# Token rows in plain column order, turned with a stride of four on TensorE

## The chip, the cores and the metric

The kernel runs on one core of one Trainium2 chip. The metric is the time of one execution on the device in microseconds (us); of the kernel before there are three, with a median of 3474.45 us (3469.91 to 3478.14). A fourth execution was recorded by the hardware profiler, and all rows below are from it. The engines are named as in the profile: PE is TensorE's matmuls, PEld its loads of the stationary operand (LDWEIGHTS), DVE is VectorE, ACT is ScalarE, POOL is GpSimd, SP is SyncE, which here only issues transfers.

## The reference, cut to what matters

The program computes two layers of a diffusion backbone on 512 latent and 256 context tokens of 1024 columns. Layer 0 mixes tokens by retention, layer 1 by latent attention. After each mixer comes a mixture of experts, and only that part is touched:

```python
f_l_in = modulate(rmsnorm(x, norm_ffn[i]), sh_fl, sc_fl)        # h * (1 + scale) + shift
def moe_ffn(h, router_w, router_bias, w_gu, w_down, sh_gu, sh_down):
    s = jax.nn.sigmoid((h @ router_w).astype(jnp.float32))       # 64 experts, 8 picked per token
    ...
    gu = lax.ragged_dot(h[tok], w_gu, sizes)                     # tok: tokens sorted by expert
    g, u = jnp.split(gu, 2, axis=-1)
    y = lax.ragged_dot(jax.nn.silu(g) * u, w_down, sizes)
```

Layer 0 sends 768 tokens through it, layer 1 the 512 latent ones. Each token goes to 8 of 64 experts; a shared expert is computed beside them. All data are fp32.

## The kernel before, in words

A stage of the kernel is a block of per-engine programs, and between two stages all engines meet at a barrier. Inside a stage each engine runs its instructions in the written order and waits on semaphores; nothing reorders them. The stages of one expert layer are: the norm (`norm_modulate`, L225), the router with the shared expert (`route`, L911), the loop over expert blocks (`experts`, L1181) and, in layer 1, the combination of the experts' results (`combine`, L1494); in layer 0 the combination is part of the next mixer.

**The norm** takes tiles of 128 tokens, six in layer 0 and four in layer 1, one token per partition and 1024 columns along it. For each tile DVE multiplies by the token's inverse root and by the scale (L316), then adds the shift (L321), and signals `h_ready`. PE then turns the tile in eight transposes of 128 x 128 (L339) into PSUM, and ACT copies that to `hT` (L289), which the router's matmuls read. SP stores each tile of `h` to DRAM (L271) as soon as it is ready, for the experts to gather rows from. `h` and the PSUM tile are double-buffered: from the third tile on, DVE waits until the tile two back is turned (`h_turned`) and stored (`h_out`). At the end of the stage SP waits for its stores.

The weights of the experts lie in DRAM so that one partition reads a stretch of whole rows: within each half of 512 model columns, partition p holds rows 4p to 4p + 3. A matmul number k of a half therefore contracts over columns k, 4 + k, 8 + k and so on, every fourth one, and the transposed tokens have to match. Before the change the add at L321 puts the columns into that order: it reads `scaled_x`, a separate tile, in plain order and writes column 4p + k of a half to place 128k + p, that is with a step of 128 elements between neighbours. The rows in DRAM have this order too, and PE transposes 128 neighbouring columns at a time. With `by_row` set, DVE also waits for its own add before it goes on.

**The expert loop.** Picks are sorted by expert into blocks of at most 128 rows, each for one expert; the loop handles two blocks per turn. For each block SP loads the expert's weights in three transfers of 1 MB, two halves of gate and up (`raw_gu`, L1252) and one of down (`raw_down`, L1258), each as soon as DVE is done with the buffer of two blocks back. ACT rounds each to fp32r (L1390, L1394), DVE subtracts to get the rest (L1448, L1452), and PE multiplies in three passes (hi x hi, lo x hi, hi x lo; L80 to L82) to get fp32 accuracy. POOL gathers the block's rows from DRAM (`rows`, L1285) and scatters the results `y` (L1297). PE's order in a turn is: transpose the rows of the block two ahead (`turn_rows`, L1330), transpose the product of this block (L1347, which waits for DVE's multiply at L1460), gate and up of the next block (24 matmuls of 512 columns), down of this block (12). ACT and DVE split the transposed rows into hi and lo (L1401, L1456).

In a transpose of this kernel the data are the stationary operand: PEld loads 128 columns of `rows` or `h`, and the 128 columns of the identity `ident` stream through. In the profile's rows `bank<-ident,rows` means just that: the streamed operand first, the loaded one second. Three further lines serve as measures below: L1100 is a DVE addition in the router whose two inputs are columns 0 and 1 of groups of eight, so it reads every eighth element; L1107 is one on plain tables; L1161 and L1460 are the same product of 256 columns, but L1460 writes it with a step of 128 elements.

Of the kernel before, what the change touches and what calls it, by code (L numbers as in the profile page):

```python
# [13 lines left out]
ALU = mybir.AluOpType  # L14
# [8 lines left out]
P = 128  # L23
D = 1024
KD = D // P
# [196 lines left out]

def norm_modulate(k, ident, layer, which, norm_w, mod_dram, tiles, x_sb, hT, hT_lo=None, x_dram=None, h_dram=None, prefetch=(), by_row=False):  # L225

    nc = k.nc
    n = len(tiles)
    t0 = tiles[0]
    streams = sorted({int(t >= TC) for t in tiles})
    with ExitStack() as ctx:
        gain = k.sb(ctx, "gain", [P, D])
        scale = k.sb(ctx, "scale", [P, 2, D])
        shift = k.sb(ctx, "shift", [P, 2, D])
        square = k.sb(ctx, "square", [P, D])
        ms = k.sb(ctx, "ms", [P, T])  # L240
        mse = k.sb(ctx, "mse", [P, T])
        root = k.sb(ctx, "root", [P, T])
        rinv = k.sb(ctx, "rinv", [P, T])
        h = k.sb(ctx, "h", [P, 2, D])
        scaled_x = k.sb(ctx, "scaled_x", [P, D]) if by_row else None
        turned = k.ps(ctx, "turned", [P, 2, D])
        x_in, scale_in, shift_in = [k.sem("ctx_in"), k.sem("x_in")], k.sem("scale_in"), k.sem("shift_in")
        squares, ms_ready, root_ready, rinv_ready = k.sem("squares"), k.sem("ms_ready"), k.sem("root_ready"), k.sem("rinv_ready")
        scale_ready, scaled, h_ready = k.sem("scale_ready"), k.sem("scaled"), k.sem("h_ready")
        h_turned, hT_ready, lo_ready = k.sem("h_turned"), k.sem("hT_ready"), k.sem("lo_ready")  # L250
        h_out, prefetched = [k.sem("h_out0"), k.sem("h_out1")], k.sem("prefetched")
        block = ctx.enter_context(nc.Block())

        @block.sync
        def _(sp):
            if x_dram is not None:
                sp.dma_start(x_sb[:, 0:TC], x_dram[0].rearrange("b (t p) d -> p (b t) d", p=P)).then_inc(x_in[0], 16)
                sp.dma_start(x_sb[:, TC:T], x_dram[1].rearrange("b (t p) d -> p (b t) d", p=P)).then_inc(x_in[1], 16)
            sp.dma_start(gain[:], norm_w.partition_broadcast(P)).then_inc(scale_in, 16)
            for s in streams:  # L260
                row = mod_dram[s, layer]
                sp.dma_start(scale[:, s], row[(which + 1) * D:(which + 2) * D].partition_broadcast(P)).then_inc(scale_in, 16)
            for s in streams:
                row = mod_dram[s, layer]
                sp.dma_start(shift[:, s], row[which * D:(which + 1) * D].partition_broadcast(P)).then_inc(shift_in, 16)
            for dst, src in prefetch:
                sp.dma_start(dst, src).then_inc(prefetched, 16)
            if h_dram is not None:
                for i, t in enumerate(tiles):
                    sp.wait_ge(h_ready, i + 1)  # L270
                    sp.dma_start(h_dram[i * P:(i + 1) * P, :], h[:, i % 2]).then_inc(h_out[i % 2], 16)  # L271
                for j in range(2):
                    sp.wait_ge(h_out[j], 16 * (n // 2))
            if prefetch:
                sp.wait_ge(prefetched, 16 * len(prefetch))

        @block.scalar
        def _(act):
            for i, t in enumerate(tiles):
                if x_dram is not None and t in (0, TC):  # L280
                    act.wait_ge(x_in[t // TC], 16)
                if i:
                    act.wait_ge(squares, i)
                act.activation(square[:], x_sb[:, t], ACT.Square, accum_out=ms[:, t:t + 1]).then_inc(squares, 1)
            act.wait_ge(ms_ready, 1)
            act.activation(root[:, t0:T], mse[:, t0:T], ACT.Sqrt).then_inc(root_ready, 1)
            for i, t in enumerate(tiles):
                act.wait_ge(h_turned, i + 1)
                act.activation(hT[:, :, i * P:(i + 1) * P], turned[:, i % 2].rearrange("p (k m) -> p k m", k=KD),  # L289
                               ACT.Copy).then_inc(hT_ready, 1)  # L290

        @block.vector
        def _(dve):
            def split(i):
                dve.wait_ge(hT_ready, i + 1)
                at = slice(i * P, (i + 1) * P)
                dve.tensor_tensor(hT_lo[:, :, at], turned[:, i % 2].rearrange("p (k m) -> p k m", k=KD), hT[:, :, at].bitcast(F32),
                                  ALU.subtract).then_inc(lo_ready, 1)

            dve.wait_ge(scale_in, 16 * (1 + len(streams)))  # L300
            for s in streams:
                dve.scalar_tensor_tensor(scale[:, s], scale[:, s], 1.0, gain[:], ALU.add, ALU.mult).then_inc(scale_ready, 1)
            dve.wait_ge(squares, n)
            dve.tensor_scalar(mse[:, t0:T], ms[:, t0:T], 1.0 / D, EPS, ALU.mult, ALU.add).then_inc(ms_ready, 1)
            dve.wait_ge(root_ready, 1)
            dve.reciprocal(rinv[:, t0:T], root[:, t0:T]).then_inc(rinv_ready, 1)
            dve.wait_ge(rinv_ready, 1)
            dve.wait_ge(scale_ready, len(streams))
            for i, t in enumerate(tiles):
                s = int(t >= TC)  # L310
                if i >= 2:
                    dve.wait_ge(h_turned, i - 1)
                    if h_dram is not None:
                        dve.wait_ge(h_out[i % 2], 16 * (i // 2))
                plain = scaled_x[:] if by_row else h[:, i % 2]
                dve.scalar_tensor_tensor(plain, x_sb[:, t], rinv[:, t:t + 1], scale[:, s], ALU.mult, ALU.mult).then_inc(scaled, 1)  # L316
                dve.wait_ge(scaled, i + 1)
                if i == 0:
                    dve.wait_ge(shift_in, 16 * len(streams))
                if by_row:  # L320
                    dve.tensor_tensor(h[:, i % 2].rearrange("q (s k p) -> q s p k", s=2, p=P), plain.rearrange("q (s p k) -> q s p k", s=2, p=P),  # L321
                                      shift[:, s].rearrange("q (s p k) -> q s p k", s=2, p=P), ALU.add).then_inc(h_ready, 1)
                else:
                    dve.tensor_tensor(plain, plain, shift[:, s], ALU.add).then_inc(h_ready, 1)
                if by_row:
                    dve.wait_ge(h_ready, i + 1)
                if hT_lo is not None and i:
                    split(i - 1)
            if hT_lo is not None:
                split(n - 1)  # L330

        @block.tensor
        def _(pe):
            for i in range(n):
                pe.wait_ge(h_ready, i + 1)
                if i >= 2:
                    pe.wait_ge(hT_ready if hT_lo is None else lo_ready, i - 1)
                for kk in range(KD):
                    mm = pe.transpose(turned[:, i % 2, kk * P:(kk + 1) * P], h[:, i % 2, kk * P:(kk + 1) * P], ident[:])  # L339
                mm.then_inc(h_turned, 1)  # L340


# [838 lines left out]
def experts(k, ident, layer, book, h_dram, y_dram):  # L1181
# [8 lines left out]
    HK = KD // 2  # L1190
    with ExitStack() as ctx:
# [13 lines left out]
        rows = k.sb(ctx, "rows", [P, 2, D])  # L1205
# [7 lines left out]
        turn_ps = bank[:, 0:2].rearrange("p b n -> p (b n)")  # L1213
# [13 lines left out]
        turned, xT_hi_ready, xT_ready, gu_done, silu_ready, prod_ready = (  # L1227
            k.sem(x) for x in ("turned", "xT_hi_ready", "xT_ready", "gu_done", "silu_ready", "prod_ready"))
# [93 lines left out]
        def _(pe):  # L1322
            last = last_pair(pe)

            def turn_rows(i, j, first=False):
                pe.wait_ge(rows_in[j], 16 * (i + 1))
                if not first:
                    pe.wait_ge(xT_ready, 2 * i + j)
                for kk in range(KD):
                    mm = pe.transpose(turn_ps[:, kk * P:(kk + 1) * P], rows[:, j, kk * P:(kk + 1) * P], ident[:])  # L1330
                mm.then_inc(turned, 1)

            def gate_up(i, j):
# [30 lines left out]
            for way in range(2):  # L1364
                mm = pe.transpose(small_ps[:, way * book.blocks:(way + 1) * book.blocks], table_f[:, way],
                                  ident[0:book.blocks, 0:book.blocks])
            mm.then_inc(table_turned, 1)
            turn_rows(0, 0, first=True)
            turn_rows(0, 1)
            gate_up(0, 0)  # L1370
# [968 lines left out]
```

## Time and profile before

| | |
|---|---|
| median of three runs | 3474.45 us |
| the profiled execution | 3477.34 us, span 3475.6 us |
| mean granted clock of TensorE | 0.918 of full speed |
| busy share of the span | PE 86%, PEld 66%, DVE 63%, ACT 45%, POOL 29% |
| transfers | 735.58 MB, mean 212 GB/s |

The span is the time from the first to the last instruction of the profiled execution; some 1.7 us lie around it. PE's busy time is not work at full speed: matmuls are pipelined, and the time of one contains its way through the array, so two that follow one another closely overlap in the records. How long PE needs for a series is read from the starts, or from the busy time of a merged row less that of one instruction. The granted clock is a share of 2.4 GHz; 0.50 is 1.2 GHz. "DMA share" is the mean busy share of the core's 16 DMA engines.

### The profile page before, as it was taken

The page shows a single profiled execution, that of the slowest core. Times are in us where ns is not written, and L with a number is a line of the kernel's source. Part 1 is how long each engine was busy: PE and PEld are TensorE (multiplying, and loading weights), DVE is VectorE, ACT ScalarE, POOL GpSimd, SP SyncE. Part 2 cuts the span into 40 slices and gives each one's busy share as a digit, 9 for nine tenths or more (in the row PEclk, how much of TensorE's full clock was granted, in tenths as well). Part 3 has the DMA queues.
Part 4 walks back from the last instruction along what each step waited for, and adds up shares of the span by engine and source line. Part 5 has one row for each costly group of instructions (what it writes and reads, how often), then busy time and mean ns, then how long its engine had stood idle before and what let it go on. Part 6 is the DMA issues. An engine that isn't in the chain of part 4 may idle for free. (4 is left out here: it accounts for less than half of the span.)

```text
span 3475.6 us, 43337 instructions
## 1 busy us (share of the span) xinstructions
PE 2978.3 (86%) x14791; PEld 2281.3 (66%) x14791; DVE 2192.5 (63%) x2426; ACT 1580.0 (45%) x1773; POOL 1001.0 (29%) x832
## 2 busy tenths in 40 slices
PE   6999989999887959999999926868887599999992
PEld 2987969879576538877777724324454488777781
DVE  3553645537343459888888858232235599888896
ACT  2222222212221138877887822123321488878881
POOL 0000000000000334565555614023202334556550
PEclk7999999999998879999999967878887799999996
DMA  4441523314052159999999963100012699999995
GB/s 178 131 125 50 161 74 98 113 49 146 25 190 80 63 213 391 392 371 387 394 380 385 386 277 130 52 5 0 0 55 90 254 388 375 360 374 377 360 353 232
DMA packets 204211, 735.58 MB, mean 212 GB/s; under 512 B 37412, under 2 KB 84726, under 8 KB 144966
## 3 DMA queue, kind: packets, MB, share of 16 engines
q1 hardware_dynamic: 142184, 631.18, 49.0%
q0 software_dynamic: 45888, 87.37, 6.6%
q10 hardware_dynamic: 16032, 15.57, 1.3%
q8 instruction: 71, 1.16, 0.1%
q14 instruction: 36, 0.29, 0.0%
HBM read 711.59 MB, written 89.51 MB: 230 GB/s over the span
## 5 line engine op out<-in xcount | busy, mean ns | idle before, releaser
L1448 DVE TENSOR_TENSOR gu_lo<-raw_gu,gu_hi 128x2048 fp32r<-128x2048 f32 x288 | 659.9, 2292 | 115.9 <-ACT gu_hi L1390 114.5
L1390 ACT ACTIVATE gu_hi<-raw_gu 128x2048 fp32r<-128x2048 f32 x288 | 552.0, 1917 | 262.4 <-DMA raw_gu<-in_exp_w_gu 262.0
L80 PE MATMUL bank<-gu_hi,xT_hi 128*128 128x512 f32 x1152 | 468.0, 406 | 6.1 <-DVE gu_lo L1448 6.1
L80 PE MATMUL bank<-w_hi,hT_hi 128*128 128x256 f32 x1536 | 444.1, 289 | 17.7 <-issue 10.4
L82 PE MATMUL bank<-gu_hi,xT_lo 128*128 128x512 f32 x1152 | 456.0, 396 | 0.0
L81 PE MATMUL bank<-gu_lo,xT_hi 128*128 128x512 f32 x1152 | 454.8, 395 | 0.0
L82 PE MATMUL bank<-w_hi,hT_lo 128*128 128x256 f32 x1536 | 438.0, 285 | 0.0
L81 PE MATMUL bank<-w_lo,hT_hi 128*128 128x256 f32 x1536 | 435.2, 283 | 0.0
L1285 POOL DMA_INDIRECT rows<-h,from_row x144 | 329.9, 2291 | 123.2 <-POOL from_row L1282 122.3
L1452 DVE TENSOR_TENSOR down_lo<-raw_down,down_hi 128x2048 fp32r<-128x2048 f32 x144 | 330.2, 2293 | 37.6 <-ACT down_hi L1394 24.9
L1297 POOL DMA_INDIRECT y<-y,to_row x144 | 189.6, 1317 | 550.2 <-ACT y L1414 514.6
L80 PEld LDWEIGHTS bank<-w_hi,hT_hi 128*128 128x128 f32 x1536 | 293.4, 191 | 36.0 <-issue 28.4
L81 PEld LDWEIGHTS bank<-w_lo,hT_hi 128*128 128x128 f32 x1536 | 295.6, 192 | 0.0
L82 PEld LDWEIGHTS bank<-w_hi,hT_lo 128*128 128x128 f32 x1536 | 291.9, 190 | 0.0
L1394 ACT ACTIVATE down_hi<-raw_down 128x2048 fp32r<-128x2048 f32 x144 | 277.4, 1926 | 0.9 <-DMA raw_down<-in_exp_w_down 0.7
L80 PEld LDWEIGHTS bank<-gu_hi,xT_hi 128*128 128x128 f32 x1152 | 217.9, 189 | 52.0 <-DVE gu_lo L1448 7.6
L82 PEld LDWEIGHTS bank<-gu_hi,xT_lo 128*128 128x128 f32 x1152 | 217.7, 189 | 50.5
L81 PEld LDWEIGHTS bank<-gu_lo,xT_hi 128*128 128x128 f32 x1152 | 218.4, 190 | 44.2
L80 PE MATMUL bank<-down_hi,prodT_hi 128*128 128x512 f32 x576 | 226.7, 394 | 3.4 <-DVE prodT_lo L1465 3.4
L82 PE MATMUL bank<-down_hi,prodT_lo 128*128 128x512 f32 x576 | 227.1, 394 | 0.0
L81 PE MATMUL bank<-down_lo,prodT_hi 128*128 128x512 f32 x576 | 226.3, 393 | 0.0
L1293 POOL COPY to_row<-row_of 128x1 uint32 (+1 forms) x144 | 208.9, 1451 | 0.1
(309 smaller groups left out, 4889.7 us busy)
## 6 DMA issues: line engine op xcount, KB each, us to landing
raw_gu<-in_exp_w_gu SPq DMA_DIRECT2D x288, 1024.0 KB, 15.3
raw_down<-in_exp_w_down SPq DMA_DIRECT2D x144, 1024.0 KB, 14.8
ada<-in_ada_w SPq DMA_DIRECT2D x80, 512.0 KB, 3.7
picked<-y SPq DMA_DIRECT2D x20, 2048.0 KB, 13.5
w<-in_ret_w_in SPq DMA_DIRECT2D x32, 1024.0 KB, 5.8
ada<-in_ada_w SPq DMA_DIRECT2D x4, 2048.0 KB, 18.7
raw_wo<-in_ret_w_o SPq DMA_DIRECT2D x8, 1024.0 KB, 5.0
oT<-oT ACTq DMA_DIRECT2D x24, 256.0 KB, 2.6
```

The lines of the kernel that those rows point to most:

```text
L80: pe.matmul(out, hi, w_hi, start=first, stop=False)
L81: pe.matmul(out, hi, w_lo, start=False, stop=False)
L82: return pe.matmul(out, lo, w_hi, start=False, stop=final)
L1285: pool.indirect_dma_start(rows[:, j], None, h_dram, bass.IndirectOffsetOnAxis(ap=from_row[:, j:j + 1], axis=0), bounds_check=h_dram.shape[ ...
L1293: pool.tensor_copy(to_row[:, j:j + 1], row_of[:, 1, bass.ds(b, 1)]).then_inc(to_ready, 1)
L1297: pool.indirect_dma_start(y_dram, bass.IndirectOffsetOnAxis(ap=to_row[:, j:j + 1], axis=0), y[:, j], None, bounds_check=book.picks - 1, oo ...
L1390: act.activation(gu_hi[:, j, s * HK:(s + 1) * HK], raw_gu[:, j, s], ACT.Copy).then_inc(gu_hi_ready[s], 1)
L1394: act.activation(down_hi[:, j], raw_down[:, j], ACT.Copy).then_inc(down_hi_ready, 1)
L1448: dve.tensor_tensor(gu_lo[:, j, at], raw_gu[:, j, s], gu_hi[:, j, at].bitcast(F32), ALU.subtract).then_inc(gu_ready[s], 1)
L1452: dve.tensor_tensor(down_lo[:, j], raw_down[:, j], down_hi[:, j].bitcast(F32), ALU.subtract).then_inc(down_ready, 1)
```

## The change

The add of the shift writes in place and in plain column order; the separate tile `scaled_x` and the wait of DVE for its own add are gone. The rows in DRAM are thus in plain order as well. PE picks the columns instead: where it transposed 128 neighbouring columns it now loads every fourth of 512, a step of 4 fp32 elements, both in the norm (L339) and in the expert loop (L1330). The results `hT`, `xT_hi` and `xT_lo` have the same contents in the same order as before. No instruction is added to a loop and none is removed.

```diff
+HK = KD // 2
+
+
+def by_rows(x):
+    return x.rearrange("q (s p k) -> q s k p", s=2, p=P)
...
-        scaled_x = k.sb(ctx, "scaled_x", [P, D]) if by_row else None
...
-                plain = scaled_x[:] if by_row else h[:, i % 2]
+                plain = h[:, i % 2]
                 dve.scalar_tensor_tensor(plain, x_sb[:, t], rinv[:, t:t + 1], scale[:, s], ALU.mult, ALU.mult).then_inc(scaled, 1)
...
-                if by_row:
-                    dve.tensor_tensor(h[:, i % 2].rearrange("q (s k p) -> q s p k", s=2, p=P), plain.rearrange("q (s p k) -> q s p k", s=2, p=P),
-                                      shift[:, s].rearrange("q (s p k) -> q s p k", s=2, p=P), ALU.add).then_inc(h_ready, 1)
-                else:
-                    dve.tensor_tensor(plain, plain, shift[:, s], ALU.add).then_inc(h_ready, 1)
-                if by_row:
-                    dve.wait_ge(h_ready, i + 1)
+                dve.tensor_tensor(plain, plain, shift[:, s], ALU.add).then_inc(h_ready, 1)
...
-                    mm = pe.transpose(turned[:, i % 2, kk * P:(kk + 1) * P], h[:, i % 2, kk * P:(kk + 1) * P], ident[:])
+                    cols = by_rows(h[:, i % 2])[:, kk // HK, kk % HK] if by_row else h[:, i % 2, kk * P:(kk + 1) * P]
+                    mm = pe.transpose(turned[:, i % 2, kk * P:(kk + 1) * P], cols, ident[:])
...
-                    mm = pe.transpose(turn_ps[:, kk * P:(kk + 1) * P], rows[:, j, kk * P:(kk + 1) * P], ident[:])
+                    mm = pe.transpose(turn_ps[:, kk * P:(kk + 1) * P], by_rows(rows[:, j])[:, kk // HK, kk % HK], ident[:])
```

## Rows read from the trace of the kernel before

**Rows 1.** The page, part 1: busy time, share of the span, instructions.

```profile
PE 2978.3 (86%) x14791; PEld 2281.3 (66%) x14791; DVE 2192.5 (63%) x2426; ACT 1580.0 (45%) x1773; POOL 1001.0 (29%) x832
```

**Rows 2.** Windows of the expert loops, busy us and count for `rows`; clock, DMA share, GB/s.

```profile
1289.60:1429.70 140.10, 15.51 (x121) 13.98 (x121) 0.00 (x0) 19.43 (x15) 1.00 0.98 388
1429.70:2000.50 570.80, 59.09 (x456) 53.17 (x456) 0.00 (x0) 154.47 (x56) 1.00 1.00 383
2756.66:2956.02 199.36, 21.74 (x168) 19.63 (x168) 0.00 (x0) 27.55 (x21) 1.00 0.99 376
2956.02:3384.90 428.88, 44.55 (x344) 40.17 (x344) 0.00 (x0) 118.09 (x42) 1.00 0.98 366
```

**Rows 3.** Waits, 1429.7 to 2000.5: us in total, times, longest.

```profile
ACT gu_hi L1390 <- DMA raw_gu<-in_exp_w_gu: 108.9, 110, 1.8
...
PEld bank L1347 <- DVE prod L1460: 35.8, 48, 1.2
```

**Rows 4.** Waits, 1289.6 to 1429.7.

```profile
ACT gu_hi L1390 <- DMA raw_gu<-in_exp_w_gu: 3.9, 6, 1.2
```

**Rows 5.** Timeline of layer 0's norm: start us, us, instruction, count.

```profile
1120.96 1.28 DVE L316 SCALAR_TENSOR_TENSOR scaled_x<-x,rinv,scale 128x1024 f32<-128x1024 f32 x1
...
1120.98 1.97 PE L339 MATMUL turned<-ident,h 128*128 128x128 f32 x8 [1.34 <-DVE h L321]
1122.28 1.95 DVE L321 TENSOR_TENSOR h<-scaled_x,shift 128x1024 f32<-128x1024 f32 x1
1122.99 1.02 ACT L289 ACTIVATE hT<-turned 128x1024 f32<-128x1024 f32 x1 [2.28 <-PE turned L339]
1124.26 1.28 DVE L316 SCALAR_TENSOR_TENSOR scaled_x<-x,rinv,scale 128x1024 f32<-128x1024 f32 x1
```

**Rows 6.** Adds of the shift, layers' and first norm: ns minimum/median/maximum, starts, shape.

```profile
L321 DVE TENSOR_TENSOR h<-scaled_x,shift x10: 1918/1945/1947, 1115.7 to 2628.4; 128x1024 f32<-128x1024 f32 x10
...
L218 DVE TENSOR_TENSOR h<-h,shift x6: 1224/1224/1227, 62.4 to 80.0; 128x1024 f32<-128x1024 f32 x6
```

**Rows 7.** DMA issues by line: count, KB each, median us to landing.

```profile
h<-h SPq DMA_DIRECT2D x10, 512.0 KB, 2.6
```

**Rows 8.** Timeline of PE and PEld in one block of layer 0's loop.

```profile
1810.74 1.03 PEld L1330 LDWEIGHTS bank<-ident,rows 128*128 128x128 f32 x8
1810.97 1.04 PE L1330 MATMUL bank<-ident,rows 128*128 128x128 f32 x8
...
1812.35 0.20 PEld L1347 LDWEIGHTS bank<-ident,prod 128*128 128x128 f32 x2 [0.58 <-DVE prod L1460]
1812.35 0.44 PE L1347 MATMUL bank<-ident,prod 128*128 128x128 f32 x2 [0.34 <-DVE prod L1460]
```

**Rows 9.** Instructions on tile `rows`: ns minimum/median/maximum, starts, shape.

```profile
L1330 PEld LDWEIGHTS bank<-ident,rows x1152: 137/141/231, 1262.6 to 3385.6; 128*128 128x128 f32 x192
L1330 PE MATMUL bank<-ident,rows x1152: 270/272/477, 1262.6 to 3385.7; 128*128 128x128 f32 x192
```

**Rows 10.** DVE lines with steps (L1100, L1460) and plain (L1107, L1161), as rows 9.

```profile
L1100 DVE TENSOR_TENSOR gs<-best x2: 216/230/244, 1162.8 to 2650.9; 128x48 f32<-128x48 f32 x1, 128x32 f32<-128x32 f32 x1
...
L1107 DVE TENSOR_TENSOR beats<-beats,ties x2: 424/492/559, 1164.7 to 2652.4; 128x384 f32<-128x384 f32 x1, 128x256 f32<-128x256 f32 x1
...
L1161 DVE TENSOR_TENSOR prod<-act_g,bank x10: 412/420/422, 1180.8 to 2686.8; 128x256 f32<-128x256 f32 x10
...
L1460 DVE TENSOR_TENSOR prod<-act_g,bank x144: 595/608/634, 1275.5 to 3400.8; 128x256 f32<-128x256 f32 x144
```

**Rows 11.** Timeline of PE in layer 1's output projection, first and last of 54 starts.

```profile
2595.19 0.39 PE L82 MATMUL acc<-wo_hi,oT_lo 128*128 128x512 f32 x1
...
2607.43 0.39 PE L82 MATMUL acc<-wo_hi,oT_lo 128*128 128x512 f32 x1
```

**Rows 12.** Timeline of PE, the router's matmuls of layer 0.

```profile
1137.52 20.71 PE L1025 MATMUL bank<-router_w,hT 128*128 128x64 f32 x96 [1.37 <-PEq L235]
```

**Rows 13.** Instructions on tile `turned`: ns minimum/median/maximum, starts, shape.

```profile
L339 PE MATMUL turned<-ident,h x80: 418/421/476, 1117.7 to 2632.0; 128*128 128x128 f32 x80
```

## Prediction

> **What bounds the kernel now.** I read the page first: PE is the busiest engine over the whole span, DVE second [rows 1]. That average mixes very different stages, so next came the two stages that the diff touches, the norm in front of the router and the loop over expert blocks, each once per layer.
>
> The expert loop, cut by time and counted by its row transposes [rows 2]: eight transposes belong to one block of rows, so in layer 0 the first stretch holds 15 blocks in 140.10 us (9.34 us each) and the second 456/8 = 57 blocks in 570.80 us (10.01 us each). In layer 1 it is 21 blocks in 199.36 us (9.49) and 43 in 428.88 us (9.97). TensorE's granted clock is 1.00 in all four, that is 2.4 GHz, and the DMA engines are 0.98 to 1.00 busy. The waits say which of the two paces is whose. In the long stretch of layer 0, ACT waits 108.9 us for the weights' DMA, which passes on through DVE until the load of the product's transposes waits 35.8 us for DVE, in 48 of 57 blocks [rows 3]. In the short stretch before it the same wait of ACT is 3.9 us [rows 4]. So the reader should see two regimes: at first PE sets the pace (9.34 and 9.49 us of PE work a block) while transfers queue up, and from then on the transfers do (10.01 and 9.97 us). PE's slack per block in the second regime is 10.01 - 9.34 = 0.67 us in layer 0 and 9.97 - 9.49 = 0.48 us in layer 1. That slack decides this case.
>
> The norm: DVE is without a break, a multiply of 1.28 us and an add of 1.95 us per tile, the next multiply 3.30 us after the last (1120.96 to 1124.26). PE and ACT follow inside that pace [rows 5]. Six tiles in layer 0 and four in layer 1: the 10 adds of [rows 6].
>
> **The norms: what goes.** The add wrote every fourth source column to a neighbouring place, 1945 ns; the same add written in plain order, in the first norm, takes 1224 ns [rows 6]. Ten times 0.721 us is 7.2 us, on the path since DVE sets the pace. The wait of DVE for its own add goes too; between the two instructions there is no gap of note, so nothing for it. What is late next: the multiply now writes the buffer of the tile two back, whose store to DRAM takes 2.6 us from issue to landing [rows 7]. The new pace is 1.28 + 1.22 + 0.07 (the gaps in today's 3.30) = 2.57 us, so a tile two back has landed about when DVE wants its place: a loss of some 0.07 us at three of the ten tiles, 0.2 us. PE's eight transposes of a tile (1.97 us, at half clock) fit under 2.57 us. The last tile's transposes and copy (1.97 and 1.02 us) stay behind the last add as they are. Gain: 7.0 us, bounds 5 to 7.5 us.
>
> **The loops: what is added.** No instruction is added, but each of the eight loads of a block (PE takes the rows as the stationary operand, so they come in by LDWEIGHTS, and the identity streams) now reads every fourth fp32 column. No row shows PE doing that. Today two such loads end 0.06 us apart after an idle time (0.20 us for the pair [rows 8], 0.14 for one [rows 9]), and the transposes follow one another every (1.04 - 0.27)/7 = 0.110 us [rows 8, 9], each load running beside the pass of the identity before it. So a load may grow from 0.06 to about 0.11 us at no cost, and since it isn't what paces the transposes now, it can't give a gain either: the lower bound is zero.
>
> How long does the strided load take? The nearest rows, all for fp32: DVE reading every eighth column of a table takes (244 - 216)/16 = 1.75 ns an element, against (559 - 424)/128 = 1.05 ns in plain order; DVE writing with a step of 128 takes 0.73 ns an element more (608 against 420 ns for 256) [rows 10], and the norm's add 0.70 ns more (1945 against 1224 for 1024) [rows 6], both 1.75 to 1.8 ns in all. Reading and writing, with steps of 8 and of 128, come out at one time, so it looks like a time of the memory rather than of one operation. PE fits it: 512 plain columns streamed from SBUF, 54 matmuls from 2595.19 to 2607.43, take 226.7 ns each [rows 11], which is 1.77 ns for four neighbouring columns. If four neighbours are what one access brings, and an access takes 1.75 ns, then a load that uses one column of each four takes 128 x 1.75 = 224 ns. I take this value, an estimate, because both engines' rows give the same time. The other end, DVE's ratio in place of its time (1.75/1.05 = 1.67 times 0.06 us), gives 0.10 us and hides completely.
>
> That a load longer than its matmul sets the pace is shown by the router: its matmuls stream only 64 columns and still follow each other at 20.71/96 = 0.216 us at half clock [rows 12], what the norm's transposes of 128 columns take at the same clock ((1.97 - 0.42)/7 = 0.22 [rows 5, 13]). So at 224 ns the spacing becomes about 0.225 us. The first of the eight loads lies under the last matmul of the block before (its load starts 1810.74, its pass 1810.97 [rows 8]); seven spacings grow by 0.115 us: 0.81 us a block. In the norms PE runs at half clock with a spacing of 0.22 us already, and nothing is lost there.
>
> Does 0.81 us a block show? PE's work per block becomes 9.34 + 0.81 = 10.15 us in layer 0 and 9.49 + 0.81 = 10.30 us in layer 1, both above the transfers' 10.01 and 9.97. So PE sets the pace throughout, and the transfers wait for it. Layer 0: 72 blocks x 10.15 = 730.8 us against 140.10 + 570.80 = 710.9, +19.9 us. Layer 1: 64 x 10.30 = 659.2 against 628.2, +31.0 us. The later end of turning also delays the gather that refills the rows; it is wanted only two blocks later, so nothing for it. If the slack weren't there, 136 x 0.81 = 110 us would show; the slack hides 59 of them.
>
> **The sum.** -7.0 + 19.9 + 31.0 = +43.9 us. The profiled execution took 3477.34 us (span 3475.6 and 1.7 around it), 2.9 us above the median; 3521 on its scale, 3474.45 + 43.9 = 3518 us on that of the median. Bounds of the size: a spacing of 0.213 us gives 0.72 a block, +14 and +25 us, and 3506; one of 0.24 us gives 0.91, +27 and +37, and 3532.
>
> **The rivals.**
> *The strided load hides* (a load of 0.11 us or less). For it: the room is there, nearly twice today's load, and the ratio of DVE's rows would fit in. Against it: PE's own plain stream runs at the same 1.75 ns per four columns. Then the loops cost nothing and the norms give their 7.0 us, less some 0.6 us for spacings a few ns longer where PE sets the pace: 3468 us, faster than before. The point from which it decides is a load of 0.11 us; up to a spacing of about 0.18 us the slack of 0.67 and 0.48 us would still cover most. The Trainium skill, on the page "SBUF — State Buffer", section "Door 1: The DMA port swizzle", speaks for this rival in one sentence, that fp32 may be strided by 4 for free, and against it in the one before, that two hits on a 16-byte line are needed to hide the access; by the first alone the time would be 3468 us. No row of the kernel before shows a stride of four on PE, so the page doesn't settle it.
> *In between*: a spacing of 0.16 us, +0.35 us a block, PE's work 9.69 and 9.84 us, still below the transfers. Layer 0 hides it, in layer 1, where single blocks have no slack, up to half shows (0 to 11 us): -7 to +4, about 3472 us.
> *The slack doesn't help*: if the wait for the product grows with PE in every block because the transfers are themselves issued behind PE's progress, all 110 us show: 3474 - 7 + 110 = 3577. Against it: ACT waits for landings, not for PE, in the long stretches [rows 3].
> *The load hides and TensorE's clock rises in the norm*: eight transposes in 2.57 in place of 3.30 us keep PE busier; the router's matmuls after it, 20.71 us at half clock in layer 0 [rows 12] and two thirds of that in layer 1, could then run at twice the pace, 17 us, with 2 us of the last transposes: 3449 us. Against it: the clock didn't rise during those 20.71 us of unbroken matmuls.
>
> **How the numbers follow.** Load of 0.2 us and more, PE sets the pace: 0.62, 3518, its own range 3504 to 3534. Hidden: 0.25, 3468 (3464 to 3472). In between: 0.08, 3472. All shows: 0.03, 3577. Clock rises: 0.02, 3449. A measurement of this kernel tells about 0.2% (7 us) from no change; the hidden case, at -6.4, lies on that edge and goes half to either side. Faster: 0.12 + 0.02 = 0.14. Within: 0.13 + 0.07 = 0.20. Slower: 0.62 + 0.03 + 0.01 = 0.66. A range of 3466 to 3532 leaves out the tails of the forecast (0.07), a third of the hidden case (0.08) and the two extremes (0.05).
>
> **What would show it.** In the norms: the add at 1.22 us, a pace of 2.6 us a tile, the router's first matmul 4.2 us earlier against the start of the norm in layer 0 and 2.8 in layer 1. In the loops: the eight row transposes in about 1.85 us in place of 1.04, spaced 0.22; blocks of 10.15 and 10.30 us without the change of regime; PE without idle time ahead of the product's transposes; ACT's wait for the weights near zero, and a DMA share below 0.98. I am wrong if the spacing stays near 0.11 (then the hidden rival), or if it grows and the blocks still take 10.0 us.

## The result and the profile after

The changed kernel takes 3467.86 us in the median of 20 runs (3458.91 to 3474.61), the kernel before 3473.78 us in 20 runs beside it (3467.60 to 3488.43). The ratio is 0.9978, 95% interval 0.9968 to 0.9987: 4.5 to 11.1 us faster. The forecast was 3518 us, 44 us slower. The rival "the strided load hides", at 3468 us, is what happened, though the load of 0.12 us found below lies just past the 0.11 us that it allowed. The profiled execution of the changed kernel took 3471.52 us (span 3469.8).

Page, part 1, answering [rows 1]: DVE is down by 7.6 us, PE and PEld are up by 4.9 and 19.4 us.

```profile
PE 2983.2 (86%) x14791; PEld 2300.7 (66%) x14791; DVE 2184.9 (63%) x2426; ACT 1582.4 (46%) x1773; POOL 984.1 (28%) x832
```

Timeline of layer 0's norm, to be held against [rows 5] (start us, us, instruction, idle time before it and what ended it):

```profile
1121.02 1.28 DVE L322 SCALAR_TENSOR_TENSOR h<-x,rinv,scale 128x1024 f32<-128x1024 f32 x1 [0.29 <-DMA h<-h]
1122.34 1.22 DVE L326 TENSOR_TENSOR h<-h,shift 128x1024 f32<-128x1024 f32 x1
...
1123.49 1.28 DVE L322 SCALAR_TENSOR_TENSOR h<-x,rinv,scale 128x1024 f32<-128x1024 f32 x1
1123.62 1.58 PEld L340 LDWEIGHTS turned<-ident,h 128*128 128x128 f32 x8 [1.25 <-DVE h L326]
1123.62 1.98 PE L340 MATMUL turned<-ident,h 128*128 128x128 f32 x8 [0.85 <-DVE h L326]
...
1126.29 1.28 DVE L322 SCALAR_TENSOR_TENSOR h<-x,rinv,scale 128x1024 f32<-128x1024 f32 x1 [0.26 <-DMA h<-h]
```

The add takes 1.22 us, a tile 2.47 us, or 2.80 where DVE waits 0.3 us for the store of the tile two back. Since DVE no longer waits for its own add, the next multiply starts 0.07 us before the add has ended (1123.49 against 1122.34 + 1.22). From DVE's first multiply to ACT's last copy it is 18.66 us in place of 22.83 in layer 0 and 13.41 in place of 16.21 in layer 1: 6.97 us gained. PE's eight strided transposes take 1.98 us at half clock, as long as the plain ones (1.97 [rows 5]).

The loops, in windows counted by their row transposes as in [rows 2] (PE, PEld, DVE and POOL work on `rows`; then clock, DMA share, GB/s):

```profile
1296.50:1456.90 160.40, 18.98 (x136) 19.08 (x137) 0.00 (x0) 19.58 (x17) 1.00 1.00 394
1456.90:1997.30 540.40, 60.64 (x432) 60.50 (x432) 0.00 (x0) 138.51 (x53) 1.00 0.99 384
2754.30:2926.65 172.35, 20.04 (x144) 20.12 (x144) 0.00 (x0) 24.53 (x18) 1.00 0.98 375
2926.65:3378.70 452.05, 50.26 (x360) 50.32 (x361) 0.00 (x0) 124.18 (x44) 1.00 0.98 364
```

With eight transposes a block the first stretches have 17 and 18 blocks, at 9.44 and 9.58 us (before 9.34 and 9.49), the long ones 54 and 45 blocks, at 10.01 and 10.05 (before 10.01 and 9.97). The change of regime is still there. What has grown is seen on the transposes themselves, [rows 8, 9] after the change, a timeline of one block and the instructions on tile `rows` (ns minimum/median/maximum):

```profile
1817.41 1.16 PEld L1331 LDWEIGHTS bank<-ident,rows 128*128 128x128 f32 x8
1817.64 1.12 PE L1331 MATMUL bank<-ident,rows 128*128 128x128 f32 x8
1819.34 0.20 PEld L1348 LDWEIGHTS bank<-ident,prod 128*128 128x128 f32 x2 [0.77 <-DVE prod L1461]
```

```profile
L1331 PEld LDWEIGHTS bank<-ident,rows x1152: 195/209/231, 1260.0 to 3379.4; 128*128 128x128 f32 x192
L1331 PE MATMUL bank<-ident,rows x1152: 270/283/494, 1260.0 to 3379.6; 128*128 128x128 f32 x192
```

The load's median is 209 ns in place of 141, yet the eight transposes take 1.12 us in place of 1.04: (1.12 - 0.28)/7 = 0.12 us apart, not 0.225. The first load still starts 0.23 us ahead of its pass, as before. PE still waits 0.77 us for the product behind them, and the long stretch of layer 0 shows why, as in [rows 3] (waits in us, times, longest):

```profile
ACT gu_hi L1391 <- DMA raw_gu<-in_exp_w_gu: 93.5, 95, 2.0
...
PEld bank L1348 <- DVE prod L1461: 24.8, 40, 1.1
```

### The profile page after: what moved, and what is told of

The parts are those of the page before. It is cut to its first block and busy times, and to the rows that moved or that the text cites. A ratio compares the mean times of both kernels' runs of the same rounds, so it can differ in the third digit from the quotient of the medians.

```text
span 3469.8 us, 43335 instructions
## 1 busy us (share of the span) xinstructions
PE 2983.2 (86%) x14791; PEld 2300.7 (66%) x14791; DVE 2184.9 (63%) x2426; ACT 1582.4 (46%) x1773; POOL 984.1 (28%) x832
## 5 line engine op out<-in xcount | busy, mean ns | idle before, releaser
L1391 ACT ACTIVATE gu_hi<-raw_gu 128x2048 fp32r<-128x2048 f32 x288 | 551.5, 1916 | 254.0 <-DMA raw_gu<-in_exp_w_gu 253.8
L1286 POOL DMA_INDIRECT rows<-h,from_row x144 | 320.9, 2229 | 123.2 <-POOL from_row L1283 122.3
L690 DVE SCALAR_TENSOR_TENSOR partial<-ada,silu,partial 128x512 f32<-128x512 f32 x280 | 189.5, 742 | 30.6 <-DMA ada<-in_ada_w 30.3
```

The source lines that it names most:

```text
L690: dve.scalar_tensor_tensor(partial[:, s], ada[:, q % 2, kk % 2], silu[:, kk, s:s + 1], partial[:, s], ALU.mult, ALU.add).then_inc(ada_step, 1)
L1286: pool.indirect_dma_start(rows[:, j], None, h_dram, bass.IndirectOffsetOnAxis(ap=from_row[:, j:j + 1], axis=0), bounds_check=h_dram.shape[ ...
L1391: act.activation(gu_hi[:, j, s * HK:(s + 1) * HK], raw_gu[:, j, s], ACT.Copy).then_inc(gu_hi_ready[s], 1)
```

## The experiments

**The price of a strided load, by itself.** In the changed kernel, before and after each loop, PE turns 32 partitions of 128 columns twelve times at each of eight steps; DVE adds and ACT copies 128 elements twice at each step ahead of the loops.

```diff
...
+            for step in (1, 2, 3, 4, 5, 8, 16, 32):
+                for n in range(12):
+                    pe.transpose(bank[:, 5, n * 32:(n + 1) * 32], every(step, 32), ident[0:32, 0:32])
...
```

> The changed kernel with probes of the disputed cost around each expert loop, nothing taken away. PE, ahead of the loop and again behind it, makes twelve transposes of 32 partitions x 128 columns for each step of 1, 2, 3, 4, 5, 8, 16 and 32 fp32 columns; only 32 columns of the identity stream, so the spacing is the time of the load. DVE adds and ACT copies 128 columns with the same steps, twice each, ahead of the loop. Theory A, what PE's load pays per column is a cost of its own and grows with the step: about 0.06 us for a load of step 1, 0.12 at step 4 (as the changed kernel's spacing has it), and the 0.22 us that I had forecast from step 8 on, where DVE's rows of before were measured. Theory B, DVE's 1.75 ns an element is a matter of DVE: PE stays at 0.12 us from step 4 to step 32, while DVE pays 1.75 ns at step 4 as well. Under A DVE at step 4 is cheaper than at step 8; under B it is not.

Measured: windows of PE and PEld on those transposes. First behind layer 1's loop, at full clock, the loads with steps 1, 2 and 4; then ahead of layer 0's loop, at half clock, with steps 1, 4 and 8. Each window is as long as its twelve loads take; the counts take in instructions that reach into it from beside it.

```profile
3426.68:3427.42 0.74, 0.74 (x12) 0.74 (x13) 1.00 0.00 0
3427.42:3428.85 1.43, 1.43 (x15) 1.43 (x14) 1.00 0.00 0
...
3430.21:3431.65 1.44, 1.44 (x14) 1.44 (x14) 1.00 0.08 12
```

```profile
1246.03:1247.27 1.24, 1.23 (x12) 1.24 (x12) 0.50 0.10 23
...
1250.07:1251.50 1.44, 1.44 (x15) 1.44 (x13) 0.50 0.99 416
...
1252.92:1254.24 1.32, 1.32 (x14) 1.32 (x13) 0.50 1.02 427
```

A twelfth of the window is the pace: 62 ns plain at full clock, 103 plain at half clock (the first still at 62, then 107), 120 with a step of 2 or 4 at either clock, 110 with a step of 8, which this run shows at half clock only. DVE's adds, two in each window, at steps 1, 2 and 4, and below them ACT's copies likewise:

```profile
1246.04:1246.68 0.64, 0.58 (x2) 0.50 0.00 0
1246.69:1247.33 0.64, 0.59 (x2) 0.50 0.24 58
...
1248.08:1248.90 0.82, 0.78 (x2) 0.50 0.07 9
```

```profile
1245.92:1246.59 0.67, 0.62 (x2) 0.50 0.00 0
1246.60:1247.29 0.69, 0.64 (x2) 0.50 0.20 48
...
1248.12:1249.05 0.93, 0.87 (x2) 0.50 0.34 52
```

DVE pays 0.10 us per 128 elements for a step of 4 (0.8 ns an element), ACT 0.125 (1.0 ns), neither anything to speak of for a step of 2. PE's load pays already at a step of 2 and no more at 4: 0.94 ns a column in all, and at 8, where the first theory expected 0.22 us, it is 110 ns. So the second theory holds: the price differs by engine and isn't one time of the memory.

**The loads without the norms.** The kernel before, with strided loads in the loops alone:

```diff
-                    mm = pe.transpose(turn_ps[:, kk * P:(kk + 1) * P], rows[:, j, kk * P:(kk + 1) * P], ident[:])
+                    mm = pe.transpose(turn_ps[:, kk * P:(kk + 1) * P], rows[:, j].rearrange("q (s p k) -> q s k p", s=2, p=P)[:, kk // HK, kk % HK], ident[:])
```

> The strided loads of the loop alone, in the kernel before: its rows are in the permuted order, PE picks every fourth column of them, so the experts' sums are other numbers and the work is the same. Theory A: 0 to 3 us above the kernel before (the share of blocks that PE paces, some 40 of 144, times 0.09). Rival, every block pays: 13 us above, 0.4%. Blocks paced by PE take 9.43 and 9.58 us under both; blocks paced by transfers stay at 10.0 us under A and go to 10.1 under the rival.

Measured: ratio 0.9991 (0.9980 to 1.0002), 3471.14 us. Its products stand for other columns, but its trace holds the same 1152 row transposes, 144 blocks, as the kernel before:

```profile
L1330 PEld LDWEIGHTS bank<-ident,rows x1152: 195/209/231, 1261.0 to 3385.3; 128*128 128x128 f32 x192
```

The loads take as long as in the changed kernel, PE-paced blocks take 9.43 and 9.57 us, and layer 0's loop lasts 777.97 us against 777.63 before. In the loops the change costs nothing that can be measured.

**The norms without the loads, and a trap.** The changed kernel with neighbouring columns loaded in both loops:

> The changed norm alone: the loop's row transposes take 128 neighbouring columns again, so the expert loop multiplies the columns in another order than its weights (the experts' sums are other numbers, the work is the same). Theory A, the loop loses next to nothing by the strided loads because the transfers set its pace: within 3 us of the changed kernel, 7 us (0.2%) below the kernel before. Rival, the loop pays the 0.09 us a block that the trace of the changed kernel shows where PE sets the pace in every block (144 x 0.09 = 13 us): 13 us below the changed kernel, 0.5% below the kernel before. Blocks paced by PE take 9.34 and 9.49 us again under both.

Measured: ratio 0.9897 (0.9880 to 0.9913), which looks like a cost of the loads of 28 us. It isn't: the products of layer 0 stand for other columns, so layer 1 routes other tokens to other experts, and its trace holds 1136 row transposes, 142 blocks in place of 144:

```profile
L1331 PEld LDWEIGHTS bank<-ident,rows x1136: 137/141/231, 1254.0 to 3341.4; 128*128 128x128 f32 x190
```

That loop lasts 672.98 us, 28 us less than in the changed kernel. Two missing blocks of 10 us account for 20 of them. The other 8 are not accounted for; this loop moves by up to 6 us from one execution of a kernel to the next (the table below). Layer 0, whose blocks are the same, shows 776.82 us against 776.62 in the changed kernel. The next run changes layer 1's loop only; as the last layer, it has nothing routed by its results:

```diff
...
+                    cols = by_rows(rows[:, j])[:, kk // HK, kk % HK] if layer == 0 else rows[:, j, kk * P:(kk + 1) * P]
...
```

> The changed kernel, but layer 1's loop loads neighbouring columns again, so that its products stand for other columns (the layer is the last, so nothing is routed by them and the blocks stay 144). Layer 0 is as in the changed kernel. Theory (a strided load takes 120 ns where the plain one gave a spacing of 110, and the transfers' pace covers the difference): layer 1's PE-paced blocks at 9.49 us in place of 9.57, some 20 of them, -1.6 us at most; the others keep 9.9 to 10.0; ratio to the kernel before 0.997 to 0.998, the same as the changed kernel's 0.9978 within 0.001. Rival (the loads do cost what was forecast, in a form that the block paces don't show, and the norms gain more than was thought): layer 1 alone gives back tens of us, ratio 0.990 or below.

Measured: ratio 0.9976 (0.9965 to 0.9987). Layer 1's PE-paced blocks are back at 9.49 us, and its loop lasts 700.65 us against 701.05 in the changed kernel: the 0.08 us a block are there and cost nothing that the loop's time shows.

**The norm's gain taken back.** The changed kernel with an idle add of 576 columns per tile of the two norms:

```diff
...
+                if by_row:
+                    dve.tensor_tensor(square[:, 0:576], scale[:, s, 0:576], shift[:, s, 0:576], ALU.add).then_inc(slowed, 1)
+                    dve.wait_ge(slowed, i + 1)
```

> The changed kernel with an extra add of 128x576 per tile of the two norms, written to a buffer that nobody reads, so that DVE's pace there is about what it was before (1.28 + 0.70 + 1.22 + 0.07 = 3.27 us a tile in place of 3.30); the strided loads stay in the norms and in the loops. Theory (the change is worth the norms' 7 us and the loads cost nothing): the time of the kernel before, ratio 0.999 to 1.001, norms back at 34 and 23 us. What the profiles so far leave open is the attention stage, 265.5 us in the two kernels with the old pace of the norm and 254 to 261 in the eight with the new: if the pace of the norm decides when TensorE's clock rises there, it is 265 again; if the strided loads or chance do, it stays below 261. Rival (the norms' gain isn't what the change is worth): ratio stays at 0.998.

Measured: ratio 0.9992 (0.9979 to 1.0005); the point estimate has lost two thirds of the change's gain. The interval takes in no change, but also the rival's 0.998, so the total time doesn't decide between them; the stages below say more. Together with both kernels profiled a second time it sorts the stages into those that repeat and those that don't:

> The kernel before, profiled a second time, to see how far the stages repeat from one execution to the next. Theory: the norms repeat within 0.3 us; layer 1's loop within 6 us and attention within 8 us, since both differ that much between kernels that are alike there. Rival: attention at 265.5 us, its clock rising 39.6 us after its first instruction, and layer 1's loop at 696 us, belong to the kernel before and repeat within 1 us.

> The changed kernel, profiled a second time. Theory: norms of 30.2 and 20.5 us again, within 0.5; layer 1's loop anywhere from 695 to 703 us, attention anywhere from 254 to 266. Rival: attention at 260.7 us (clock rising 31.5 us after its start) and the loop at 701 us belong to the changed kernel and repeat within 1 us.

From the first to the last instruction of each stage, us, worked out from the five traces:

| | before | before again | after | after again | pace taken back |
|---|---|---|---|---|---|
| norm, layer 0 | 34.16 | 34.15 | 30.20 | 29.65 | 33.91 |
| norm, layer 1 | 23.19 | 23.38 | 20.87 | 20.56 | 23.18 |
| loop, layer 0 | 777.63 | 775.57 | 776.62 | 777.35 | 779.46 |
| loop, layer 1 | 695.54 | 701.60 | 701.05 | 704.50 | 705.82 |
| attention | 265.57 | 260.78 | 260.66 | 257.00 | 257.06 |

The two norms together repeat within 0.9 us and differ by 6.3 to 7.3 us between the kernels. Layer 1's loop moves by 6.1 us between the two executions of the kernel before, attention by 4.8, as much as the kernels differ there. The changed kernel's second loop of 704.50 us lies outside the 695 to 703 that was expected. A first reading of two traces alone would have found 5 us gained in attention and 5.5 lost in the loop; neither can be put down to the change by these traces, as the last column has the old pace of the norm and the shortest attention but one. A link by another way isn't ruled out: in the three traces with the old norm (the third is the one with strided loads in the loops alone) attention takes 260.8 to 265.6 us, in the nine with the new norm at its own pace 253.8 to 260.8. Attention's differences go with TensorE's clock: over the stage it is 0.82, 0.84, 0.84, 0.86 and 0.86 in the order of the columns. The moment at which it rises differs: 30 to 40 us into the stage it is still 0.51 in the first trace of before, and 0.91 in the second (all engines; clock, DMA share, GB/s last):

```profile
2315.10:2325.10 10.00, 10.00 (x22) 4.52 (x20) 2.68 (x6) 3.10 (x7) 1.79 (x3) 0.51 0.01 2
```

```profile
2310.60:2320.60 10.00, 10.00 (x37) 4.60 (x36) 3.79 (x8) 3.73 (x8) 1.67 (x3) 0.91 0.01 2
```

**The slack, tested with the size that was forecast.** The changed kernel with seven more plain transposes a block, about the 0.8 us that the strided loads were to cost:

```diff
+                for kk in range(7):
+                    pe.transpose(bank[:, 5, (kk % 4) * P:(kk % 4 + 1) * P], rows[:, j, kk * P:(kk + 1) * P], ident[:])
```

> The changed kernel with seven more plain transposes per block ahead of the eight (into an unused PSUM bank): 7 x 0.109 = 0.76 us more work of PE a block, about what my forecast charged for the strided loads. Tests the second half of the forecast, that such an amount exceeds the slack of the transfers. If it does, PE sets the pace of all blocks at 9.43 + 0.76 = 10.19 us in layer 0 and 9.58 + 0.76 = 10.34 in layer 1, and the time is 1.3 to 1.6% above the kernel before less 0.2%: some 45 us above it. Rival, the slack swallows most of it: under 15 us above the kernel before, with blocks of 10.0 us. Second rival, the wait grows with PE: all 0.76 x 144 = 110 us show.

Measured: 3520.10 us, ratio 1.0142 (1.0115 to 1.0169), 46 us more than the kernel before beside it. Windows of 66 blocks of layer 0 and 54 of layer 1 (columns as above; fifteen transposes a block):

```profile
1315.90:1989.50 673.60, 124.73 (x992) 121.04 (x991) 0.00 (x0) 70.06 (x66) 1.00 0.98 375
2818.20:3377.00 558.80, 101.97 (x811) 99.11 (x810) 0.00 (x0) 57.53 (x54) 1.00 0.96 353
```

That is 10.21 and 10.35 us a block, block after block, without a change of regime, 0.77 us more than the PE-paced blocks of the changed kernel and some 0.87 more than those of the kernel before. ACT's wait for the weights and the load's wait for the product don't occur in the window 1316 to 1989. PE's slack of 0.67 and 0.48 us [rows 2] is what decides, and this addition exceeds it.

**Three ways to go on.** A step of eight, with one partition holding eight neighbouring rows of the weights (the loads of the router's, the shared expert's and the experts' weights change alike and are left out here):

```diff
-    return x.rearrange("q (s p k) -> q s k p", s=2, p=P)
+    return x.rearrange("q (p s k) -> q s k p", s=2, p=P)
...
```

> The changed kernel with a step of eight columns in place of four (one partition holds eight neighbouring rows of the weights, and PE loads every eighth column of the tokens, in the norms and in the loops). The probe's loads took 110 ns at a step of 8 against 120 at a step of 4, so the theory expects the spacing of the row transposes back at 0.110 us, eight transposes in 1.03 to 1.08 us and PE-paced blocks of 9.35 and 9.50 us, and a time 0 to 3 us below the changed kernel's (ratio to the kernel before 0.9965 to 0.998). Rival (time grows with the distance between columns, or the alignment of a load's pieces matters): spacing above 0.12 and blocks above 9.5 us, ratio 0.998 to 1.01.

Measured: the loads do come closer together, and 15 blocks of layer 0 at PE's pace take 9.37 us each:

```profile
1294.00:1434.60 140.60, 15.79 (x120) 15.77 (x121) 0.00 (x0) 19.57 (x15) 1.00 1.00 396
```

The time doesn't follow: ratio 0.9995 (0.9984 to 1.0007), 3471.55 us, where 0.9965 to 0.998 was expected; the interval barely meets the changed kernel's 0.9968 to 0.9987. Its loop in layer 0 lasts 779.36 us in its trace, as long as the 779.46 with the pace taken back. The halves of the weights are now loaded in alternating stretches of four rows rather than one half after the other; whether that costs the transfers anything, and whether this kernel is slower than the changed one at all, stays open.

The product in plain order too, with a step of two in its loads:

```diff
...
-                dve.tensor_tensor(prod[:].rearrange("q (k p) -> q p k", p=P), act_g[:].rearrange("q (p k) -> q p k", p=P),
-                                  gu_ps[j][:, FF:2 * FF].rearrange("q (p k) -> q p k", p=P), ALU.mult).then_inc(prod_ready, 1)
+                dve.tensor_tensor(prod[:], act_g[:], gu_ps[j][:, FF:2 * FF], ALU.mult).then_inc(prod_ready, 1)
```

> The changed kernel, and the product of the loops is kept in plain order as well: DVE writes neighbouring columns, and PE loads every second one. Theory: DVE's multiply 0.42 us in place of 0.61, two loads of 120 ns a block (probe, step 2), the gate's copy unchanged; in the PE-paced blocks PE is up 0.01 us, in the transfer-paced ones the product is ready 0.19 us earlier and PE takes that as an idle time elsewhere: 0 to 3 us less, ratio 0.997 to 0.998. Rival (the wait for the product is on the path in every transfer-paced block): 100 blocks x 0.19 = 19 us less, ratio 0.992.

Measured: ratio 0.9982 (0.9970 to 0.9994), nothing gained on the changed kernel, though the multiply, in the profile's instructions on `prod`, is down from 608 to 414 ns:

```profile
L1461 DVE TENSOR_TENSOR prod<-act_g,bank x144: 406/414/422, 1269.9 to 3389.6; 128x256 f32<-128x256 f32 x144
```

With the transfers setting the pace of most blocks, 0.19 us a block on DVE is worth nothing that can be measured. To this a third buffer for the norm's rows was added:

```diff
-        h = k.sb(ctx, "h", [P, 2, D])
+        nh = 2 if h_dram is None else 3
+        h = k.sb(ctx, "h", [P, nh, D])
...
```

> The one before (product in plain order) and a third buffer for the norm's rows, so that the multiply waits for the store of the tile three back. Theory: the waits of 0.29 and 0.26 us for the store go, DVE's pace is 2.46 us in every tile; 0.8 us less over the ten tiles than with two buffers; ratio 0.997 to 0.998. Rival (PE's transposes or ACT's copies are late next, at half clock 1.97 us each tile plus a wait): the pace stays at 2.6 us and nothing is gained.

Measured: ratio 0.9982 (0.9972 to 0.9993). DVE's wait for the store is gone and each tile takes 2.45 us (timeline of DVE, layer 0):

```profile
1113.99 1.22 DVE L327 TENSOR_TENSOR h<-h,shift 128x1024 f32<-128x1024 f32 x1
1115.13 1.28 DVE L323 SCALAR_TENSOR_TENSOR h<-x,rinv,scale 128x1024 f32<-128x1024 f32 x1
1116.44 1.23 DVE L327 TENSOR_TENSOR h<-h,shift 128x1024 f32<-128x1024 f32 x1
```

The norms are 0.7 and 0.5 us shorter than with two buffers (29.30 and 20.10 us against 29.97 and 20.59), too little for the measured time to show. None of the three beats the changed kernel.

## Why the prediction was wrong

- **The norms: right in the sum.** It said 7.0 us, 4.2 and 2.8 by layer; 4.17 and 2.80 were found. Inside it two sizes were off and cancel, which is luck: the pace without a wait is 2.46 us rather than 2.57, as the wait of DVE for its own add, put at nothing, was worth some 0.1 us a tile, and the wait for the store is 0.3 us at three tiles rather than 0.07.
- **The price of the strided load: the step that failed.** It was put at 128 x 1.75 = 224 ns, because DVE's strided reads, its strided writes and PE's plain stream of four columns all came to 1.75 ns, and this was taken for one time of the memory. Measured, it is 120 ns. PE's load pays 0.94 ns a column where DVE pays 1.75 an element [rows 10], and unlike DVE it pays at a step of 2 already; so PE's stream of four columns in 1.77 ns told nothing of a load's price. The load's own rows [rows 8, 9] bounded it from nearer, 0.06 us plain and 0.10 by DVE's ratio, and the truth lies just above them. Between ends far apart the forecast had taken the end that more rows agreed with, from other engines, over the one that stood next to the operation.
- **What follows from that step.** With a spacing of 0.12 instead of 0.225 us the PE-paced blocks grow by 0.09 us rather than 0.81. The point of decision was named, 0.11 us, and passed by 0.01; PE's 9.44 and 9.58 us stay under the transfers' 10.0, so +50.9 us became nothing that can be measured. The change of regime, the wait for the product and ACT's wait for the weights, which were to go, are all still there, the waits somewhat shorter (93.5 us in 54 blocks where it was 108.9 in 57).
- **The slack: right.** Added PE work beyond the slack does show. At the 10.21 and 10.35 us a block of the run with seven more transposes, the forecast's own way of adding up gives 24.2 + 34.2 - 7.0 = 51 us, and 46 were measured (40 to 59 by the interval). That 46 stands so near the 44 that were forecast for 10.15 and 10.30 is partly luck.
- **The first load hidden, the norms unhurt: right.** The first load keeps its lead of 0.23 us, and eight strided transposes take 1.98 us at half clock: a load of 120 ns lies inside a spacing of 0.22 us.
- **The rival in which the clock rises.** It rose in places, at small worth. In the changed kernel's trace it is 0.98 for one tile of layer 0's norm, whose eight transposes take 1.23 us, then 0.50 again; the second trace has no such tile, and from the first multiply to the last copy it takes as long (18.65 us). In three of the nine traces with the new norm at its own pace, those of layer 1's plain loads, the step of eight and the third buffer, it rises at the end of layer 1's norm, and the router stage behind takes 73.4 us in place of 75.5. The window of that one tile in layer 0 (PE's busy time and count; clock, DMA share, GB/s):

```profile
1128.85:1131.30 2.45, 1.23 (x8) 0.98 0.53 214
```

- **The Trainium skill's two sentences** ("SBUF — State Buffer", "Door 1: The DMA port swizzle"). The time came out where the one sentence, that fp32 may be strided by 4 for free, put it, but a step of 4 is not free: it costs on PE (120 against 62 ns), DVE and ACT (0.78 and 0.87 us for two against 0.58 and 0.62) alike, and on PE it hid behind the pass of the identity and the transfers' pace. The other sentence, two hits on a 16-byte line to hide the access, agrees with DVE and ACT (0.59 and 0.64 us at a step of 2 against 0.58 and 0.62 plain), not with PE's load, which at full clock goes from 62 to 120 ns at a step of 2.
- **The chances.** The rival that came true was given 0.25. Its room was argued correctly; what spoke against it was the 1.75 ns alone. That the time lies inside the range of 3466 to 3532 us is no merit of the sum: the range reached down into the hidden case.

## What to carry to other kernels

Price an access pattern by rows of the engine and the operand that will use it; agreement among other engines is no substitute, and where none exists, a chance near one half belongs on either side of the point of decision. A reordering that costs DVE 0.7 us a tile may be nearly free as a strided load of the stationary operand, as long as that load stays near the time of the pass it hides behind, or something else sets the pace, as the transfers did here. Before a stage's difference between two traces is put down to a change, profile each kernel twice, and count the work (blocks) where an experiment alters data that later decisions rest on.

## What the runs showed of the hardware

The time of a strided fp32 load hardly depends on the step (120 ns at 2 and 4, 110 at 8, 16 and 32) or on TensorE's clock, whereas a plain one goes with the clock: 62 ns at 2.4 GHz, 103 to 107 at 1.2 GHz. The Trainium skill, "TensorE: Matmul & The Clock Gate", "LDWEIGHTS (loading the stationary operand)", puts 128 columns at 107 ns; that agrees at half clock, and the measured 62 ns at full clock decides there.

In the changed kernel's norm TensorE's clock rose for one tile and fell again, with nothing but these transposes on PE since the stage began (windows of PE; clock, DMA share, GB/s last):

```profile
1126.05:1128.85 2.80, 1.90 (x8) 0.69 0.47 187
1128.85:1131.30 2.45, 1.23 (x8) 0.98 0.53 214
1131.30:1133.35 2.05, 1.98 (x8) 0.50 0.61 248
```

Eight transposes took 1.23 us in place of 1.98 there. It gave the kernel nothing, since DVE set the pace, and the router's matmuls behind it found the clock low again.
